# Modulation groups 6 to 9 of a two-block network summed on VectorE, and the late sums placed elsewhere

**Profiler page.** The page is one execution under the profiler, slowest core; times in us unless marked ns, Lnnn a source line. Parts: engine busy times, 40 slices in busy tenths (PEclk is TensorE's granted clock), DMA queues, the critical chain, the costliest instruction groups (busy, mean ns, idle before and its releaser), DMA issues.

```text
span 813.5 us, 11682 instructions; the slowest of 8 cores (805.8 to 813.5 us)
## 1 busy us (share of the span) xinstructions
PE 773.3 (95%) x4968; PEld 583.5 (72%) x4968; DVE 442.5 (54%) x614; ACT 242.4 (30%) x332; POOL 73.1 (9%) x135
## 2 busy tenths in 40 slices
PE   2999999999999999999999899999999999989975
PEld 1576465665778888787899688888887787666643
DVE  2448595958786789866679454637245230220001
ACT  2425122132662542324235131313231013121101
POOL 4004042240001000110010011101000000000000
PEclk9999999999999999999999999999999999999999
DMA  8978886835127334684582998797755899999994
GB/s 268 318 252 249 273 223 222 246 105 196 52 95 243 128 121 139 211 261 150 168 272 83 317 313 290 263 309 248 253 199 196 297 315 327 326 339 340 339 334 149
DMA packets 36387, 191.82 MB, mean 236 GB/s; under 512 B 4720, under 2 KB 4976, under 8 KB 21104
## 3 DMA queue, kind: packets, MB, share of 16 engines
q1 hardware_dynamic: 24768, 151.82, 56.1%
q0 software_dynamic: 11136, 37.95, 15.5%
q10 hardware_dynamic: 432, 1.31, 0.4%
HBM read 182.21 MB, written 0.26 MB: 224 GB/s over the span
## 4 chain that ended last, share of the span: by engine, by line
PE 80%; DMA 7%; DVE 6%; ACT 4%; issue 2%; POOL 1%; SPq 0%; DVEq 0%; ACTq 0%
PE ps L1050 15%; PE ps L692 13%; PE ps L649 9%; PE ps L651 8%; PE ps L650 8%; PE ps L701 7%; DMA w_raw<-w_stream 4%; PE at_ps L931 3%; DMA spread<-ypad 2%; PE at_ps L789 2%; PE at_ps L1210 2%; ACT w_hi L1307 1%; PE at_ps L756 1%; PE at_ps L1142 1%; PE at_ps L1017 1%
## 5 line engine op out<-in xcount | busy, mean ns | idle before, releaser
L649 PE MATMUL ps<-h_hi,w_hi 128*128 128x512 f32 (+1 forms) x304 | 114.1, 375 | 2.7 <-DVE h_lo L1839 1.6
L651 PE MATMUL ps<-h_hi,w_lo 128*128 128x512 f32 (+1 forms) x304 | 110.1, 362 | 0.0
L650 PE MATMUL ps<-h_lo,w_hi 128*128 128x512 f32 (+1 forms) x304 | 109.9, 362 | 0.0
L692 PE MATMUL ps<-h_hi,w_hi 128*128 128x512 f32 x240 | 95.9, 399 | 0.0
L692 PE MATMUL ps<-h_lo,w_hi 128*128 128x512 f32 x240 | 93.7, 390 | 0.0
L1050 PE MATMUL ps<-w_raw,h_own 128*64 128x256 f32 x736 | 84.1, 382 | 1.1 <-DVE h_own L2112 0.8
L1918 DVE SCALAR_TENSOR_TENSOR y_sb<-ypad,cols,y_sb 128x512 f32<-128x512 f32 x112 | 75.3, 749 | 0.4 <-ACT y_sb L1453 0.4
L1707 DVE TENSOR_TENSOR w_lo<-w_raw,w_hi 128x2048 fp32r<-128x2048 f32 x28 | 64.1, 2290 | 19.8 <-ACT w_hi L1307 19.8
L1050 PEld LDWEIGHTS ps<-w_raw,h_own 128*64 128x64 f32 x736 | 51.9, 137 | 27.9 <-issue 3.1
L649 PEld LDWEIGHTS ps<-h_hi,w_hi 128*128 128x128 f32 x304 | 57.4, 189 | 16.1 <-issue 5.4
L1783 DVE SCALAR_TENSOR_TENSOR mod_acc<-mod_chunk,c_silu,mod_acc 128x1024 f32<-128x1024 f32 x42 | 53.9, 1282 | 26.0 <-DMA mod_chunk<-mod_stream 24.5
(11 more groups left out here) (272 smaller groups left out, 1214.0 us busy)
## 6 DMA issues: line engine op xcount, KB each, us to landing
w_raw<-w_stream SPq DMA_DIRECT2D x119, 1024.0 KB, 11.1
mod_chunk<-mod_stream POOLq DMA_DIRECT2D x56, 512.0 KB, 7.2
spread<-ypad POOLq DMA_DIRECT2D x64, 131.0 KB, 6.9
mod_chunk<-mod_stream SPq DMA_DIRECT2D x15, 512.0 KB, 8.3
early_chunk<-mod_stream SPq DMA_DIRECT2D x9, 512.0 KB, 8.9
y_sb<-mod_stream SPq DMA_DIRECT2D x8, 512.0 KB, 9.9
gs_sb<-mod_stream SPq DMA_DIRECT2D x8, 512.0 KB, 13.8
w_raw<-w_stream SPq DMA_DIRECT2D x6, 512.0 KB, 15.2
```

The lines of the kernel that those rows point to most:

```text
L649: nc.tensor.matmul(out_ap, a_hi, b_hi, start=start, stop=False, skip_group_check=True)
L650: nc.tensor.matmul(out_ap, a_hi, b_lo, start=False, stop=False, skip_group_check=True)
L651: last = nc.tensor.matmul(out_ap, a_lo, b_hi, start=False, stop=stop, skip_group_check=True)
L692: nc.tensor.matmul(ps[:, bank, m, :], w_hi[:, slot, k, c], part[:, k, :], start=k == 0 and part is src_hi, stop=False, skip_group_check=True)
```

**Old kernel.**

| | before |
|---|---|
| time, median of 3 runs | 816.34 us (813.38 to 922.82) |
| profiled execution | 815.26 us |
| its span, slowest core | 813.5 us (cores 805.8 to 813.5) |
| TensorE busy | 773.3 us, 95% |
| VectorE busy | 442.5 us, 54% |
| ScalarE busy | 242.4 us, 30% |
| GpSimd busy | 73.1 us, 9% |
| chain that ended last | TensorE 80%, DMA 7%, VectorE 6%, ScalarE 4% |
| HBM read | 182.21 MB |

**Computes.**

```python
s_lat = jax.nn.silu(c)
for i in range(DEPTH):                       # 0: convolution, 1: pooling
    sh, sc, gt = jnp.split((s_lat @ w_mod[i] + b_mod[i])[:, None, :], 3, axis=-1)
    h = _rms(x, norm_g[i]) * (1.0 + sc) + sh
    o = _conv_mixer(h, *args) if kind == MIX_CONV else _pool_mixer(h, *args)
    x = x + gt * o
...
mod = jnp.einsum('bd,de->be', jax.nn.silu(c_2), w_ada[l]) + b_ada[l]
shift1, scale1, gate1, shift2, scale2, gate2 = jnp.split(mod, N_MOD, axis=-1)
hmix = modulate(rmsnorm(x, g_norm1[l]), shift1, scale1)
```

**Change tried.** Groups 6 to 9 (16 chunks) become late ones, so that 24 chunks stay on TensorE and VectorE adds up 72 instead of 56. Ten of the added-up chunks are placed amid VectorE's taps (3, 3, 2 and 2 in the four pairs of blocks), two behind the convolution's statistics, and never more than three stand behind one tile. GpSimd's queue loads them, between the spread copies. There are nine late sums instead of seven, and 13 sets instead of 12; sums and turns take other places in the tiles, and the two turns that the norms need now stand inside the last tile of a layer. The early chunks have four buffers instead of five.

```diff
-    items = [("pick_h",), ("sk", 0), ("own_h",), ("sv", 0), ("late_sum", 3), ("sq", 0), ("late_turn", 8), ("split", 2), ("sq", 1), ("br", 0), ("scores", 0), ("late", 2)]
+    items = [("pick_h",), ("sk", 0), ("own_h",), ("sv", 0), ("late", 3), ("sq", 0), ("split", 2), ("late", 1), ("sq", 1), ("late", 2), ("br", 0), ("late_sum", 5), ("scores", 0),
+             ("late_turn", 9), ("late", 2)]
...
-EARLY_RING = 5
+EARLY_RING = 4
...
-MOD_SETS = ((0, 1), (1, 1), (2, 1), (3, 1), (4, 2), (6, 4), (10, 2), (12, 4), (16, 2), (18, 2), (20, 2), (22, 2))
+MOD_SETS = ((0, 1), (1, 1), (2, 1), (3, 1), (4, 2), (6, 4), (10, 2), (12, 2), (14, 2), (16, 2), (18, 2), (20, 2), (22, 2))
...
-LATE_GROUP = 10
+LATE_GROUP = 6
...
+LATE_IN = ((7, 10, 13), (7, 10, 13), (8, 11), (8, 11))
...
             def load_chunk(c):
                 slot = (c - N_FIRST) % EARLY_RING
-                if c >= N_FIRST + EARLY_RING:
-
-                    sp.wait_ge(mod_read, c - EARLY_RING + 1)
-                else:
-                    sp.wait_ge(mods_ready, FIRST_GROUPS)
+                sp.wait_ge(mod_read, c - EARLY_RING + 1)
...
+            pool.wait_ge(mods_ready, FIRST_GROUPS)
+            load_late(CHUNK_RING)
             for j in range(4):
                 spread_y(j)
-            for c in range(N_EARLY, N_CHUNKS):
...
+                load_late(len(LATE_IN[j]) if j < 3 else N_LATE - late_loaded[0])
...
             def last_tile(n, u, src_hi, src_lo):
...
+                        if h == 0 and m == 1:
+                            mod_turn(NORM_SET[u])
...
-            LATE_AT = {(N_POOL + 2, 1): (mod_turn, 6), (N_POOL + 5, 1): (late_sum, 1), (N_POOL + 7, 3): (late_sum, 2)}
+            LATE_AT = {(N_CONV + 8, 0): (late_sum, 0), (N_CONV_OUT + 2, 3): (late_sum, 1),
+                       (N_POOL + 4, 0): (late_sum, 2), (N_POOL + 5, 0): (mod_turn, 6), (N_POOL + 6, 2): (late_sum, 3), (N_POOL_OUT + 2, 2): (late_sum, 4)}
...
             def update_steps(n0, u):    # ScalarE
...
+                    if j == 2:
+                        copy_set(NORM_SET[u])
...
+                take_set(NORM_SET[u])
...
             def convolve(j, t0, t1):    # VectorE
...
+                    late(LATE_IN[j].count(t))
...
             split(N_CONV + 11, 1)
+            late(2)
             root_there(1)
...
-            update_steps(N_CONV_OUT, 2, "conv", 0, (3, 3, 2))
+            update_steps(N_CONV_OUT, 2, "conv", 0, (2, 2, 2))
...
-                late((3, 3, 2, 0)[j])
+                late((3, 3, 3, 1)[j])
...
-            update_steps(N_POOL_OUT, 3, "pool", 8, (3, 3, 0))
+            update_steps(N_POOL_OUT, 3, "pool", 8, (3, 1, 0))
```

More of the change, by code:

```diff
@@ L86, in plan @@
         items += [("split", 2 * g + 3), ("late", 2), ("sk", g + 1), ("late", 2), ("after", g), fill[2 * g], ("attend", g)]
-        items += [("split", 2 * g + 4), ("late", 2), ("sv", g + 1), fill[2 * g + 1], ("late_sum", 4 + g), ("scores", g + 1), ("late_turn", 9 + g)]
+        items += [("split", 2 * g + 4), ("late", 2), ("sv", g + 1), fill[2 * g + 1], ("late_sum", 6 + g), ("scores", g + 1), ("late_turn", 10 + g)]
         items += [("late", 2)] if g < 2 else []
@@ L211 @@
 CHUNK_RING = 3
-EARLY_RING = 5
-MOD_SETS = ((0, 1), (1, 1), (2, 1), (3, 1), (4, 2), (6, 4), (10, 2), (12, 4), (16, 2), (18, 2), (20, 2), (22, 2))
+EARLY_RING = 4
+MOD_SETS = ((0, 1), (1, 1), (2, 1), (3, 1), (4, 2), (6, 4), (10, 2), (12, 2), (14, 2), (16, 2), (18, 2), (20, 2), (22, 2))
 MAX_SET = 4
-M_CONV_GATE, M_POOL_NORM, M_POOL_GATE, M_MIX_NORM = (i + 1 for i in range(4, 8))
-LATE_GROUP = 10
+M_CONV_GATE, M_POOL_NORM, M_POOL_GATE, M_MIX_NORM = (i + 1 for i in (4, 5, 6, 8))
+LATE_GROUP = 6
 N_EARLY = MOD_CHUNKS * LATE_GROUP
 N_LATE = N_CHUNKS - N_EARLY
+LATE_IN = ((7, 10, 13), (7, 10, 13), (8, 11), (8, 11))
 def reads_of(g):
@@ L306, in build_program @@
         mod_chunk = place("mod_chunk", v, CHUNK_RING * 2 * MOD_G, F32)[:, :].rearrange("p (s k c) -> p s k c", s=CHUNK_RING, k=2)
-        early_chunk = [mod_chunk[:, i] for i in range(CHUNK_RING)]
-        early_chunk += [place(f"early_chunk_{i}", var + (92 + 4 * i) * K, 2 * MOD_G, F32)[:, :].rearrange("p (k c) -> p k c", k=2)
-                        for i in range(EARLY_RING - CHUNK_RING)]
         csil = blocks(place("csil", v + 12 * K, KB * PAD_W, F32), PAD_W)
@@ L321, in build_program @@
         first_chunk = [t[:, :].rearrange("p (s k c) -> p s k c", s=4, k=2) for t in (y_flat, gs_flat)]
+        early_chunk = [first_chunk[1][:, i] for i in range(EARLY_RING)]
         sa = blocks(place("sa", v1 + 32 * K, 2048, F32), T)
@@ L330, in build_program @@
         assert quad_at[-1] + 512 * QUADS <= v
-        quad_at += [v + 16 * K, v + 18 * K, v1 + 48 * K + 4 * (N_OWN_CONST + TB * OWN + 8)]
+        quad_at += [v1 + 40 * K, v1 + 42 * K, v1 + 48 * K + 4 * (N_OWN_CONST + TB * OWN + 8)]
         quad = [place(f"quad_{k}", o, 128 * QUADS, F32)[:, :].rearrange("p (i g c) -> p i g c", i=QUADS, g=4) for k, o in enumerate(quad_at)]
@@ L479, in build_program @@
         GAIN_AT = {0: 0, 2: 8, 3: 0}
+        NORM_SET = {2: M_POOL_NORM - 1, 3: M_MIX_NORM - 1}
         NORM_NO = {0: 0, 2: 1, 3: 2}
@@ L615, in _ @@
             for k in range(KB):
+                if k == 5:
+                    pool.wait_ge(sq_used, KB)
                 dw = c_stage[:, C_QDW + 4 * QUADS * k:C_QDW + 4 * QUADS * (k + 1)].rearrange("p (i g) -> p i g", g=4)
@@ L631, in spread_y, with load_late @@
                     pool.dma_start(spread[32 * s:32 * s + 32, :, g, :], ypad[32 * g:32 * g + 32, :, t:t + SPREAD_W]).then_inc(y_spread, 16)
+            late_loaded = [0]
+            def load_late(n):
+                for l in range(late_loaded[0], late_loaded[0] + n):
+                    c, slot = N_EARLY + l, (N_EARLY + l - N_FIRST) % CHUNK_RING
+                    if l >= CHUNK_RING:
+                        pool.wait_ge(late_step, l - CHUNK_RING + 1)
+                    pool.dma_start(mod_chunk[:, slot], mod_stream[c // MOD_CHUNKS, c % MOD_CHUNKS]).then_inc(late_in[slot], 16)
+                late_loaded[0] += n
+            pool.wait_ge(mods_ready, FIRST_GROUPS)
+            load_late(CHUNK_RING)
             for j in range(4):
                 spread_y(j)
-            for c in range(N_EARLY, N_CHUNKS):
[L637 to L643, removed]
+                load_late(len(LATE_IN[j]) if j < 3 else N_LATE - late_loaded[0])
         @block.tensor
@@ L961, in _ @@
             for j in range(2, 5):
-                tile_lows_last(N_CONV + 2 * j, mod_quarter)
+                tile_lows_last(N_CONV + 2 * j, late_quarters(N_CONV + 2 * j, mod_quarter))
                 tile_lows_last(N_CONV + 2 * j + 1, mod_quarter, amid=(lambda: conv_taps(3)) if j == 4 else None)
@@ L981, in _ @@
             split_ready(N_POOL)
-            tile_by_halves(2, N_POOL, 0, lambda: late_sum(0), (None, tile_done))
+            tile_by_halves(2, N_POOL, 0, lambda: None, (None, tile_done))
             for i in range(1, 8):
@@ L1318, in squares @@
                     if u == 1:
-                        act.wait_ge(mod_read, N_EARLY)
+                        act.wait_ge(pe_taps_done, KB)
                 elif u == 0 and k >= SQ_RING:
@@ L1349, in norm_hi, with copy_set, take_set @@
                                          bias=mods[:, c:c + 1]).then_inc(h_hi_ready, 1)
+            def copy_set(i):
+                first, n = MOD_SETS[i]
+                act.wait_ge(mod_read, reads_of(first + n))
+                act.wait_ge(mod_summed, i)
+                nc.scalar.activation(mod_copy[:, :], at_ps[:, 3, 0:TILE_W], ACT.Copy).then_inc(mod_copied, 1)
+            def take_set(i):
+                first, n = MOD_SETS[i]
+                act.wait_ge(mod_summed, i + 1)
+                nc.scalar.activation(set_cols(mods, first, n), set_ps(n), ACT.Copy).then_inc(mods_ready, 1)
             def update_steps(n0, u):
@@ L1401, in norm_by_halves @@
                     half_hi(k, 1)
[L1404 to L1415, removed]
             act.wait_ge(cols_in_s, 16)
@@ L1473, in _ @@
                 nc.scalar.activation(sa[:, 2:4, :], ps[:, (n + 1) % 2], ACT.Sigmoid).then_inc(sig_ready, 1)
-                if j in (1, 3):
-                    copy_set(4 + j // 2)
+                if j == 1:
+                    copy_set(4)
                 if j == 0:
@@ L1479, in _ @@
                 split(n + 3, (n + 1) % 2)
-                if j in (1, 3):
-                    take_set(4 + j // 2)
+                if j == 1:
+                    take_set(4)
                 if j:
@@ L1527, in _ @@
                     nc.scalar.activation(g_hi[:, 2 * j + m, :], pool_b[:, m, 0:T], ACT.Copy).then_inc(g_hi_ready, 1)
[L1528 to L1531, removed]
             for j in range(4):
@@ L1534, in _ @@
                 done(n)
+                if j == 0:
+                    copy_set(6)
                 if j == 3:
@@ L1538, in _ @@
                 split(n + 2, n % 2)
+                if j == 1:
+                    take_set(6)
                 if j == 3:
@@ L1771, in late @@
```

(2 more changed lines are left out.)

**Estimate beforehand.** TensorE was taken to bound the kernel where the change acts. The terms -8.4 + 0.6 + 1.3 - 0.7 + 0.5 gave -6.7 us, from about 815 to 808 us, range 803 to 814.

**Outcome.** Run time went up by 0.92%.

| | before | after |
|---|---|---|
| time, median | 815.17 us (4 runs, lowest 813.38) | 821.93 us (821.17 to 822.4, 4 runs) |
| ratio | | 1.0092, 95% interval 1.0076 to 1.0109 |
| profiled execution | 815.26 us, span 813.5 us | 821.17 us, span 819.4 us |
| median span of the 8 cores | 809.3 us | 817.2 us |
| TensorE busy | 773.3 us | 766.0 us |

In some runs the cores of one die, sometimes of both, get a lower clock (922.82 us for the kernel before); ratios here leave such runs out, medians in us do not.

A forecast was written before the change was run, and what follows sets the result against it.

The forecast's parts named there:

- What the chunks cost TensorE: Sixteen early chunks leave TensorE between 103 and 163 us, at about 0.65 us each, saving 10.4 us.
- two sums and a turn: Two more late sums and one more set turn come back on TensorE, about a chunk each, costing 2.0 us.
- VectorE in the convolution: Ten more chunks amid VectorE's taps make it arrive last, losing 0.6 us in the second pair and 1.3 at the end.
- The first spread copies: Less chunk traffic beside the first spread transfers, for which TensorE waited 1.48 us, was to win 0.7 us.
- Six more chunks beside the third layer's weights: Behind the convolution, six more chunks streamed beside the second block's weights were to cost perhaps 0.5 us.
- The strongest way to end slower: VectorE delays products and spread transfers of all four pairs, while moved chunks hold up the second block's weights: 819 us.

The follow-up runs named there:

- the five experiments: Changed kernel with sixth sum behind first scores (831.16 us), three loads left out (812.12), nothing ahead of first scores (841.46), three chunks a layer earlier (809.4), or unaltered (819.7).

**Why the prediction was wrong.**

Forecast were 808 us and a gain of 6.7 us; measured were 821.93 us and a loss of 0.92% (interval 0.76 to 1.09%).

**The main cause.** In the third layer the change puts six chunks and a sum over them ahead of the first attention scores. Three of the six are in the buffers; the other three can only be requested when the buffers are read, at 447.6 to 450.4 us, in the middle of the layer's weight stream. The last lands after 17.4 us. TensorE works in order and stands for it: 8.7 us at the sum, and 4.1 us at a small transposition whose place VectorE has first to clear, behind a weight tile's low part and a chunk. With these three chunks loaded and added up in the pooling layer, where chunks landed in a median of 5.9 us, the sum ahead of them one tile earlier and all else the same, the kernel took 809.4 us against 819.7 us for the change on the same chip. With the loads of the three left out, so that VectorE added up old contents, the ratio to the kernel before was 0.9998 instead of 1.0092 to 1.0100.

**What the chunks cost TensorE: the step right, the size too small.** The forecast took 0.65 us for each of sixteen chunks, 10.4 us, from the distance of the two matmuls next to a chunk (0.88 us instead of 0.23). But the next matmul is held up too: it starts 0.34 us and not 0.23 behind the one at 107.45 us (kernel before, core 7):

```profile
107.79 0.39 PE L692 MATMUL ps<-h_lo,w_hi 128*128 128x512 f32 x1
```

A whole pair of tiles tells more, from its first matmul to the taps behind it, on core 0 with eight chunks before and without any after:

```profile
133.22 0.50 PE L692 MATMUL ps<-h_hi,w_hi 128*128 128x512 f32 x1
161.24 1.04 PE L931 MATMUL at_ps<-spread,quad 128*32 128x512 f32 x8
...
127.28 0.50 PE L700 MATMUL ps<-h_hi,w_hi 128*128 128x512 f32 x1
149.26 1.06 PE L942 MATMUL at_ps<-spread,quad 128*32 128x512 f32 x8
```

That is 28.02 against 21.98 us, 0.75 us for a chunk and 12.1 us for sixteen. Read in the same way a sum costs 0.8 us (the last pair of tiles took 21.87 us with one after and 21.09 us without before) and a turn 0.9 us (the taps of the third pair 7.88 and 7.01 us); the forecast had 2.0 us for two sums and a turn. Between the second product and the centring one turn has gone and one sum has come, so TensorE has 12.2 us less to do there, and the centring comes 12.0 us sooner. Up to the third layer 3.8 us of that go again: one more sum and two more turns stand on the way, and TensorE waits 1.5 us for VectorE at a sum in the pooling layer, where it waited at none before.

**VectorE in the convolution: the order right, the price too high.** It was said that VectorE would now arrive last and that this would cost 1.9 us. VectorE does arrive last, its taps and sums run without a gap, but of 12.2 us only about 0.2 us were lost (an estimate from the figures above).

**The first spread copies: the wrong sign.** TensorE's wait for them was to shrink by 0.7 us. It grew: the time from VectorE's first product for the convolution's input to its second, between which the first taps lie, had a median of 35.6 us instead of 34.0, and six cores of eight waited for the copies instead of two. The change loads chunks through GpSimd's queue, which carries the copies too: its share of the DMA time in 60 to 100 us rose from 21.5% to 43.6% on core 0. That this is the cause was not tested, and with the convolution unchanged the five experiments had medians of 34.1 to 35.2 us.

These three misses and the waits of the pooling layer nearly cancel: 7.2 us were forecast to be in hand ahead of the third layer's chunks, and 6.6 us were. That the two are close is luck.

**Six more chunks beside the third layer's weights, "at perhaps 0.5 us": the step that failed.** It was mis-sized by a factor of nearly thirty: between the layer's first key copy and the second group of heads 14.3 us were lost. The number was no sum over rows. The rows to be read were there: the slice row of the page before has DMA digits of 9, 9 and 8 in 447 to 508 us, and the kernel before had kept the first stretch of the layer free of chunk loads (none issued between 425 and 472 us on any core). And the diff shows a sum directly ahead of the scores, with three loads that must wait for a buffer. The strongest way to end slower, 819 us, named late chunks as one part, but for holding up weights and not for a wait of TensorE at a sum, and it lay outside the stated range.

**The clock adds to it.** The granted clock fell to 0.50, the level of 1.2 GHz, in 460 to 470 us, after TensorE had stood for most of 14 us, and the sum then took 1.08 us instead of 0.64 and the scores 4.4 us instead of 2.4 us. That is 2.4 us of the 14.3. The rest are the 12.8 us of waits, less what the kernel before waited at that transposition (0 to 2.0 us). The Trainium skill, "TensorE: Matmul & The Clock Gate", section "HAM oscillation", describes this pattern, a wait for a DMA after which the next work starts at the lower clock; this trace agrees (the wait for the DMA is VectorE's, and TensorE waits for VectorE), with 0.50 in the stretch of the wait and 1.00 again from 480 us on.

**What stays open.** With the three chunks a layer earlier the kernel was 0.28% faster than the one before (interval 0.09 to 0.46%), about 2 us. Its median core, in the median of the runs, was 4.5 us faster (802.6 against 807.1 us), of 6.8 us in hand at its third layer. On three of eight cores weights arrived late at the gate and the clock was 0.66 to 0.76 in 460 to 470 us; the kernel's time is that of its slowest core. How much of the difference that is was not separated, and the chips differ (the kernel before took 815.17, 811.34 and 811.22 us on three of them), so that traces across chips are good to a few us only.

**What to carry to other kernels.**

Work that is moved off the busiest engine takes its loads and its waits with it: for each load find when its buffer comes free and what else is being transferred then, and take its time to land from a stretch with that traffic. Read what the moved piece costs the busiest engine from a whole tile with it and one without, not from its two neighbours (0.75 against 0.65 us here). A point at which an in-order engine consumes moved work (here a sum of eight matmuls, 0.6 us) should stand where its last load was requested long before; with a ring of three buffers only three chunks can be ready at the gate of a stage that floods the transfers. Where such a gate exists, place the loads ahead of it rather than the consumer behind it: moving the sum behind the scores brought 1.0 us at the next group of heads, moving three chunks a layer forward 10.3 us in all.

**What the runs showed of the hardware.**

- Transfers that share the engines slow each other in both directions. In 440 to 480 us of the kernel after, GpSimd's queue had 25.1% of the DMA time and the weights' queue 74.6%; a chunk took 12.3 us instead of the 7.2 us of 380 to 420 us, and a 1 MB weight tile 16.3 us (median) instead of 12.0 in the kernel before, where the weights had 94.6% (core 3 after, core 0 before). On cores 0, 3, 5 and 7 a weight tile took 14.9 to 18.0 us after, 10.1 to 12.0 us before, and 11.8 to 13.2 us with the loads of three chunks left out:

```profile
q1 hardware_dynamic: 1359, 9.89, 74.6%
q0 software_dynamic: 834, 3.08, 25.1%
...
w_raw<-w_stream SPq DMA_DIRECT2D x9, 1024.0 KB, 16.3
mod_chunk<-mod_stream POOLq DMA_DIRECT2D x6, 512.0 KB, 12.3
```

  The Trainium skill, "DMA: Bandwidth & Descriptors", section "Queues, rings and completion order", says that each engine takes packets in turn from the queues for which it has work. The stretched landings on both queues agree with that; how the engines alternate is not resolved in any run here.
- TensorE's clock fell on every core of the change in this stretch (mean 0.57 to 0.71 in 455 to 475 us) and on five of eight cores not at all once the three chunks came earlier (1.00). On the other three, where TensorE had waited 1.9 to 2.9 us at one place, it was 0.83.
